# A recurrent mixer with one product per level and tokens on the output's partitions; weight tiles in two parts; jobs that go block by block

**Profile.** How to read it: one execution, slowest core, us unless ns; L and a number is a source line. 1 busy time by engine, 2 the same in 40 slices (tenths; PEclk the granted TensorE clock), 3 DMA queues, 4 the chain that set the end, 5 groups by cost and what they waited for, 6 DMA issues and landing times.

```text
span 3519.7 us, 54731 instructions
## 1 busy us (share of the span) xinstructions
PE 3227.1 (92%) x23328; PEld 3035.8 (86%) x23328; DVE 1974.5 (56%) x3582; ACT 1025.0 (29%) x1553; POOL 845.1 (24%) x388
## 2 busy tenths in 40 slices
PE   6899999898899968999999799988999998899997
PEld 5699989888888857999999688877999897799997
DVE  1386475356666642682854455525747563694863
ACT  2232232221111102332322355523323223332322
POOL 0122223321111102223233111121322331233232
PEclk8899999999999958999999999988999999899999
DMA  8133333211111101333322111112333312122121
GB/s 327 69 132 132 132 114 122 77 56 41 34 47 45 40 5 54 123 132 132 124 92 78 48 46 48 51 42 87 132 132 132 113 53 92 51 73 76 48 83 59
DMA packets 95714, 305.91 MB, mean 87 GB/s; under 512 B 11248, under 2 KB 19696, under 8 KB 94832
## 3 DMA queue, kind: packets, MB, share of 16 engines
q1 hardware_dynamic: 85104, 286.71, 23.0%
q10 hardware_dynamic: 10368, 15.70, 1.3%
HBM read 297.65 MB, written 4.72 MB: 86 GB/s over the span
## 4 chain that ended last, share of the span: by engine, by line
PE 84%; DVE 12%; ACT 2%; issue 1%; DMA 1%; SPq 0%; ACTq 0%; DVEq 0%
PE acc L430 55%; PE acc L447 10%; PE acc L413 3%; PE acc L459 3%; PE acc L502 2%; PE acc L634 2%; PE acc L635 2%; DVE hgrn_qf L1348 2%; PE acc L515 2%; PE acc L703 1%; PE acc L492 1%; DVE ffn_sq L1165 1%; DVE h_lo L1179 1%; DVE ffn_acc_v L1543 1%; DVE ffn_rstd L1153 1%; DVE ffn_acc_a L1543 1%
## 5 line engine op out<-in xcount | busy, mean ns | idle before, releaser
L405 POOL TENSOR_TENSOR w_lo<-w_raw,w_hi 128x1024 fp32r<-128x1024 f32 (+2 forms) x384 | 844.9, 2206 | 2637.4 <-ACT w_hi L815 2637.4
L430 PE MATMUL acc<-h_hi,w_hi 128*128 128x320 f32 x2816 | 891.2, 316 | 48.0 <-DVE h_lo L1179 48.0
L430 PE MATMUL acc<-h_lo,w_hi 128*128 128x320 f32 x2816 | 876.7, 311 | 0.0
L430 PE MATMUL acc<-h_hi,w_lo 128*128 128x320 f32 x2816 | 876.6, 311 | 0.0
L815 ACT ACTIVATE w_hi<-w_raw 128x1024 fp32r<-128x1024 f32 (+2 forms) x384 | 368.5, 964 | 815.9 <-DMA w_raw<-in_wall 393.4
L1543 DVE SCALAR_TENSOR_TENSOR ffn_acc_v<-acc,ffn_conv,ffn_acc_v 128x441 f32<-128x441 f32 (+3 forms) x880 | 541.2, 615 | 99.5 <-ACT ffn_acc_v L1090 99.5
L430 PEld LDWEIGHTS acc<-h_hi,w_hi 128*128 128x128 f32 x2816 | 534.1, 190 | 61.0 <-issue 30.6
L1543 DVE SCALAR_TENSOR_TENSOR ffn_acc_a<-acc,ffn_conv,ffn_acc_a 128x441 f32<-128x441 f32 (+3 forms) x880 | 542.3, 616 | 64.4 <-ACT ffn_acc_a L1090 54.5
L430 PE MATMUL acc<-g_hi,w_hi 128*128 128x320 f32 x1664 | 524.3, 315 | 24.8 <-DVE ffn_acc_a L1543 14.5
L430 PEld LDWEIGHTS acc<-h_lo,w_hi 128*128 128x128 f32 x2816 | 535.1, 190 | 0.0
L430 PEld LDWEIGHTS acc<-h_hi,w_lo 128*128 128x128 f32 x2816 | 534.4, 190 | 0.0
(11 more groups left out here) (190 smaller groups left out, 3623.4 us busy)
## 6 DMA issues: line engine op xcount, KB each, us to landing
w_raw<-in_wall SPq DMA_DIRECT2D x288, 512.0 KB, 4.0
mod_late<-in_wall SPq DMA_DIRECT2D x152, 512.0 KB, 3.3
mod_early<-in_wall SPq DMA_DIRECT2D x40, 512.0 KB, 8.0
w_raw<-in_wall SPq DMA_DIRECT2D x64, 256.0 KB, 2.9
w_raw<-in_wall SPq DMA_DIRECT2D x32, 384.0 KB, 3.0
box<-box_in ACTq DMA_DIRECT2D x2, 3008.0 KB, 16.4
x<-in_x SPq DMA_DIRECT2D x1, 2560.0 KB, 21.7
out_y<-pool_h SPq DMA_DIRECT2D x8, 320.0 KB, 3.0
```

What stands on the lines that cost most here:

```text
L405: nc.gpsimd.tensor_tensor(w_lo[j][:, 0:used], w_raw[j][:, 0:used], w_hi[j][:, 0:used].bitcast(F32), ALU.subtract).then_inc(lo_done, 1)
L430: mm = nc.tensor.matmul(result[j][:, c0:c1], w, h, start=(k == 0 and u == 0), stop=(k == nk - 1 and u == 2))
```

**Starting point.**

- median of 3 runs: 3514.69 us (3513.03 to 3518.75)
- the profiled execution: 3521.5 us, its span 3519.7 us
- TensorE busy: 3227.1 us (92%), 23328 records
- VectorE busy: 1974.5 us (56%)
- ScalarE busy: 1025.0 us (29%)
- GpSimd busy: 845.1 us (24%)
- mean granted clock of TensorE: 0.954 of 2.4 GHz

**Task.**

```python
q, iv, g, zf, zb = split(h @ w_in, 5)
f = lb + (1 - lb) * sigmoid(z);  k = 1 - f
state = exp(last) * state + einsum('sc,sv->cv', k * exp(last - cum), v)
out   = einsum('ts,sv->tv', scores, v) + einsum('tc,cv->tv', q * exp(cum), state)
# scores[t, s] = sum_c q[t,c] k[s,c] exp(cum[t,c] - cum[s,c]),  s <= t
o = rms_norm(o_fw + reverse(o_bw), norm_g) * silu(g);   y = o @ w_out
```

**Modification.** In the recurrent mixer the forward and the backward direction lie side by side in one tensor each (`f2`, `qq`, `kk`, `tot`). For a level, ScalarE copies the keys of both directions into one tensor in which the runs alternate between them (`cross` into one of two buffers `k_turns`), and TensorE makes one product per block with 128 columns, whose moving operand is read from `qq` in the same alternating runs by an access pattern (`crossed`). VectorE's update of the keys waits for the copy and its update of the queries for the product; levels 6 and 7 are put into `scores` by ScalarE (`blocks`). The output has tokens on the partitions: ScalarE sums squares by activations with a sum (`squares`), the reciprocal is that of 128 x 5 numbers, and five turns bring the normed output back (`output_turned`). ScalarE takes all five results of a head's projections, which use one accumulator, `result[0]`, instead of two; it also copies v and the turned keys. The steps of the next head's projections are spread over other places. Tiles with more than four blocks of weights are rounded and subtracted in two parts, and TensorE waits for the first part at block 0 and for the second at block 4. In `job` the blocks are the outer loop now.

The diff, cut to its core:

```diff
+SPLIT = KT // 2
+def parts_of(n):
+    nk = PLAN[JOBS[n]][3]
+    return [(0, nk)] if nk <= SPLIT else [(0, SPLIT), (SPLIT, nk)]
...
+        f2, qq, tot = [hg(n, 2 * U) for n in ("f2", "qq", "tot")]
+        kk = nc.alloc_sbuf_tensor_at("hgrn_kk", [P, 2 * T], F32, offset=g_base + 7 * unit)
+        kt = nc.alloc_sbuf_tensor_at("hgrn_kt", [P, 2 * T], F32, offset=g_base + 17 * unit)
...
+        def crossed(t, at, m):
+            base = t[:]
+            return bass.AP(tensor=base.tensor, offset=at, ap=[base.ap[0], (2 * m, P // (2 * m)), (T + m, 2), (1, m)])
...
+                for i, (a, b) in enumerate(parts_of(n)):
+                    cols = slice(a * P, b * P)
+                    pl.wait_ge(hi_done, SPLIT_BEFORE[n] + i + 1)
+                    nc.gpsimd.tensor_tensor(w_lo[j][:, cols], w_raw[j][:, cols], w_hi[j][:, cols].bitcast(F32),
+                                            ALU.subtract).then_inc(lo_done, 1)
...
-                pe.wait_ge(lo_done, n + 1)
                 if n >= SLOTS:
                     pe.wait_ge(job_used, n - (SLOTS - 1))
-                for c0, c1 in HALVES:
-                    for k in range(nk):
-                        if h_at is not None and c0 == 0:
-                            pe.wait_ge(h_ready, h_at + k + 1)
-                        wk = slice(k * P, (k + 1) * P)
+                for k in range(nk):
+                    if k in (0, SPLIT):
+                        pe.wait_ge(lo_done, SPLIT_BEFORE[n] + k // SPLIT + 1)
+                    if h_at is not None:
+                        pe.wait_ge(h_ready, h_at + k + 1)
+                    wk = slice(k * P, (k + 1) * P)
+                    for c0, c1 in HALVES:
...
+                    def level_of(h, level):
+                        bank = acc[1 if level % 2 else 2]
+                        if level == 0:
+                            pe.wait_ge(k_begun, h + 1)
+                        elif level == 1:
+                            pe.wait_ge(q_begun, h + 1)
+                            if h:
+                                pe.wait_ge(st_ready, h)
+                        else:
+                            pe.wait_ge(q_updated, LEVELS * h + level - 1)
+                            pe.wait_ge(masked, (LEVELS + 1) * h + level - 1)
+                        if level:
+                            pe.wait_ge(k_crossed, LEVELS * h + level)
+                        m = 1 << (level - 1) if level else 0
+                        for c in range(5):
+                            at = slice(c * P, (c + 1) * P)
+                            if level == 0:
+                                mm = nc.tensor.matmul(bank[:, at], k_sum[:, at], q[:, at], start=True, stop=True)
+                            else:
+                                mm = nc.tensor.matmul(bank[:, at], k_turns[level % 2][:, at], crossed(qq, c * P, m), start=True, stop=True)
+                        mm.then_inc(level_done, 1)
...
+                    steps(5 * KT)
+                    level_of(0, 0)
...
+                        steps(KT // 2)
+                        for level in range(1, LEVELS + 1):
+                            if level == 4 and h:
+                                output_turned(h - 1)
+                            if level == 6:
+                                if h:
+                                    pe.wait_ge(o_full, h)
+                                pe.wait_ge(job_used, n0 + 5 * h + 4)
+                                tokens(acc[3], v_t, 5).then_inc(v_turned, 1)
+                            level_of(h, level)
+                            steps(KT // 2)
+                        pe.wait_ge(k_updated, LEVELS * (h + 1))
...
+                        steps(3)
+                        pe.wait_ge(kt_ready, 2 * (h + 1))
+                        pe.wait_ge(masked, (LEVELS + 1) * (h + 1))
+                        for u, (side, c) in enumerate([(0, 0), (0, 1), (0, 2), (0, 4), (1, 3), (1, 2), (1, 1), (1, 4)]):
+                            mm = nc.tensor.matmul(acc[1][:, u * P:(u + 1) * P], kt[:, side * T + c * P:side * T + (c + 1) * P],
+                                                  v_tok[:, c * P:(c + 1) * P], start=True, stop=True)
                         mm.then_inc(ds_done, 1)
+                        if h + 1 < HEADS:
+                            level_of(h + 1, 0)
+                        steps(3)
                         pe.wait_ge(states_ready, h + 1)
                         for c in range(5):
                             at = slice(c * P, (c + 1) * P)
-                            terms = [(v_tok[:, at], scores[:, at])]
+                            terms = [(scores[:, at], v_tok[:, at])]
                             if c < 4:
-                                terms += [(states[:, c * P:(c + 1) * P], qf[:, at]),
-                                          (states[:, (4 + c) * P:(5 + c) * P], qb[:, at])]
+                                terms += [(qq[:, T + c * P:T + (c + 1) * P], states[:, c * P:(c + 1) * P]),
+                                          (qq[:, at], states[:, (4 + c) * P:(5 + c) * P])]
                             mm = product(acc[3][:, at], terms)
                         mm.then_inc(o_done, 1)
-                        head_norm(hd, acc[2])
-                        hd += 1
+                        steps(2)
...
+                    def take(h, part):
+                        n = n0 + 5 * h + part
+                        act.wait_ge(job_done, n + 1)
+                        if part in (0, 3):
+                            nc.scalar.activation((q if part == 0 else v_t)[:], result[0], ACT.Copy).then_inc(job_used, 1)
+                        elif part == 4:
+                            nc.scalar.activation(gates[h % 2][:], result[0], ACT.Sigmoid).then_inc(sig_done, 1)
+                        else:
+                            f = f2[:, (part - 1) * T:part * T]
+                            if part == 1 and h:
+                                act.wait_ge(q_updated, LEVELS * (h - 1) + 1)
+                            nc.scalar.activation(f, result[0], ACT.Sigmoid).then_inc(job_used, 1)
+                            act.wait_ge(job_used, n + 1)
+                            act.wait_ge(lb_sem, 3)
+                            at = (part - 1) * KT + h
+                            nc.scalar.activation(f, f, ACT.Identity, bias=lb[:, at:at + 1],
+                                                 scale=lb[:, 2 * KT + at:2 * KT + at + 1]).then_inc(f_ready, 1)
+                        ahead(n + 1)
...
+                    def cross(h, level):
+                        if level == 1:
+                            act.wait_ge(k_begun, h + 1)
+                        else:
+                            act.wait_ge(k_updated, LEVELS * h + level - 1)
+                        if h or level > 1:
+                            act.wait_ge(level_done, (LEVELS + 1) * h + level - 1)
+                        m = 1 << (level - 1)
+                        dst = k_turns[level % 2][:].rearrange("p (b h m) -> p b h m", h=2, m=m)
+                        nc.scalar.activation(dst, crossed_all(kk, m), ACT.Copy).then_inc(k_crossed, 1)
...
+                        cross(h, 2)
+                        if more:
+                            take(h + 1, 0)
+                        cross(h, 3)
+                        cross(h, 4)
+                        if more:
+                            take(h + 1, 1)
+                        cross(h, 5)
+                        cross(h, 6)
+                        if h:
+                            high_gated(h - 1)
+                        if more:
+                            take(h + 1, 2)
+                        act.wait_ge(v_turned, h + 1)
+                        nc.scalar.activation(v_tok[:], acc[3][:, 0:T], ACT.Copy).then_inc(v_ready, 1)
+                        cross(h, 7)
+                        blocks(h, 6)
+                        blocks(h, 7)
+                        if more:
+                            take(h + 1, 3)
+                        turned_keys(h)
+                        if more:
+                            cross(h + 1, 1)
+                            take(h + 1, 4)
...
+                    def update_k(h, level):
+                        m, nb, t, at = totals(level)
+                        dve.wait_ge(k_crossed, LEVELS * h + level)
+                        V.tensor_tensor(crossed_all(kk, m), crossed_all(kk, m), crossed_total(t, at, m), ALU.mult).then_inc(k_updated, 1)
+                        pair = t[:].rearrange("p (d x) -> p d x", d=2)[:, :, at:at + 2 * nb].rearrange("p d (b h) -> p d b h", h=2)
+                        out_at = sum(T >> i for i in range(1, level))
+                        new = tot[:].rearrange("p (d x) -> p d x", d=2)[:, :, out_at:out_at + nb]
+                        link(V.tensor_tensor(new, pair[:, :, :, 0], pair[:, :, :, 1], ALU.mult))
+                    def update_q(h, level):
+                        m, nb, t, at = totals(level)
```

(32 more changed lines are left out.)

300 lines of the change are left out of this document (148 added, 152 removed).

**Effect.** Run time went down by 4.3%.

The changed kernel takes 3364.97 us (median of 4 runs, 3362.22 to 3367.68) against 3513.87 us: ratio 0.9571, interval 0.9559 to 0.9583, 148.9 us less. The forecast was 3370 us, 145 us less.

A forecast was written before the change was run, and what follows sets the result against it. The recurrent layer was taken as bound by TensorE's count of products and waits at fixed places of each head. Layer 125 us plus loop order 22 less 2 for weights made 145 us, so 3370 us, range 3335 to 3430.

The forecast's parts named there:

- The count of products: Recurrent layer's levels: one product per level and block, 35 fewer at 0.222 us, 7.8 us less a head.
- The states: Output products' wait for six state updates: nothing, covered by next head's level 0 and three projection steps; uncovered 2.75 us.
- One accumulator: Head's projections: four of five changes of part cost nothing, the gate's drain 2.0 us.
- The fifth rival: Single accumulator: 40 changes of part waiting 4.5 us more each give 3550 us; chance 0.02 for slower.
- Lower clock and what I could not place: Each head of the recurrent layer: 1.5 us for lower clock after waits, plus 1.0 us unplaced.
- The last head: End of the recurrent layer: 23.8 us of levels, 1.9 ahead and 23.1 behind, 49 us against 81.
- The loop order: First job of each feed-forward stage: 5.6 us less in each of four layers, 22 us; other jobs unchanged.
- Weights in two parts: Weight tiles rounded in halves: costs nothing, except 2 us allowed for ScalarE in the attention layer.
- The jumps: Level products' moving operand read in jumps: 0 to 0.22 us a product, taken as 0; up to 8.9 us at level 1.
- The second: Rival: ScalarE's and VectorE's queues become the bound, three places a head slip 2 to 3 us, 3426 us; chance 0.2.
- The third: Rival: products of levels 1 and 2 take double because of the jumps, 18 us, 3388 us; chance 0.08.
- The fourth: Rival, better: gate wait and clock losses hidden, 51.1 us a head, 3340 us; chance 0.05.

The follow-up runs named there:

- the gate covered: Changed kernel with the last two projection steps of a head moved ahead of the output products: 3347.02 us, ratio 0.9521.
- the loop order alone: Kernel before with one edit, the blocks as the outer loop of `job`: 3505.16 us, ratio 0.9973.
- the keys copied twice: Changed kernel with ScalarE copying each level's keys twice, one copy behind the other: 3364.29 us, ratio 0.9569.
- the cover taken away: Changed kernel with level 0 of the next head and three projection steps behind the output products instead of ahead: 3391.09 us, ratio 0.9649.

**Why the prediction held, point by point.**

**The count of products.** Right, and shown twice. The prediction summed a head to 51.1 us of products; with every wait gone it takes 51.68 us with TensorE busy throughout (the gate covered). 35 products at 0.222 us were to be worth 7.8 us a head; putting them back makes a head 7.2 us longer (60.83 us from level 1 to level 1) and costs 65.4 us in all. (By the 0.215 us of the earlier trace rows the 70 products of before are 15.1 us, not 15.6.) By the prediction's own terms the 18.3 us that a head lost are 8.6 us of products (59.7 to 51.1), 7.8 of waits (9.8 to 2.0) and 2.5 of lower clock, less 0.6 that the jumps cost. Of the waits the experiments tried the one for the states; the largest, for totals (30.4 us in the earlier trace rows), was not tried by itself.

**The norm and the reciprocal.** The long reciprocal alone is worth 17.3 us in the changed kernel. What the products with ones and the waits beside them were worth by themselves was not tried.

**The states.** Right: no wait with the cover. Without it I gave 2.75 us a head; it is 4.2 in six of seven heads, since the products behind the wait run slower, and 2.6 in the one where they do not.

**One accumulator.** Right: four changes of part cost nothing, and the gate's was taken at 2.0 us: covering it saves 1.97 us in each of six heads (in the first head the wait for level 0 stands in its place, and the last has no steps). The fifth rival, that the accumulator turns it round, had nothing in the trace.

**Lower clock and what I could not place.** Too much: 1.5 and 1.0 us a head, but the granted clock is 1.00 over the whole head, and what is left beyond the count of 51.1 and the gate is 0.6 us. I had carried the 2.5 us of lower clock for 9.8 us of waits over to waits of 2 us. So a head takes 53.66 us and not 55.6. Seven heads are 13.6 us. The heads begin 62.4 us behind the start of the norm and not 61.4, so 12.6 us are left of it, and they make the 13 us by which the layer gained more than the 125 us of the sum. (The terms that lead to 759 us add up to 757.9 or, with 1.0 us for each of three takes, to 759.9.)

**The last head.** 49 us by the sum, 48.8 measured, but its parts differ: 5.1 us of waiting ahead of the levels instead of 1.9, and some 2.5 us less behind them. That they cancel is luck. The 5.1 us are ScalarE's sigmoid of the gate (0.70), VectorE's product with it (0.82) and the queries' two products, which take 1.76 and 1.88 us beside a subtraction on GpSimd and 0.81 each in the first head, where none runs:

```profile
747.03 0.81 DVE L1459 TENSOR_TENSOR hgrn_qq<-hgrn_q,hgrn_f 128x640 f32<-128x640 f32 x1
...
1125.70 3.07 POOL L445 TENSOR_TENSOR w_lo<-w_raw,w_hi 128x512 fp32r<-128x512 f32 x2 [10.30 <-ACT w_hi L879]
...
1125.88 1.76 DVE L1459 TENSOR_TENSOR hgrn_qq<-hgrn_q,hgrn_f 128x640 f32<-128x640 f32 x1
1127.57 1.88 DVE L1460 TENSOR_TENSOR hgrn_qq<-hgrn_q,hgrn_f 128x640 f32<-128x640 f32 x1
```

No run took the subtraction away.

**The loop order.** The step that failed: 5.6 us a stage, 22 us. In the traces of the loop order alone and of the changed kernel it is 10 and 14 us, and 9.0 us timed. The 1.2 us were misread: what starts at 717.96 is not the next job but the eighth block of the same one, for the 198 matmuls from there on are 33 steps, one more than the four jobs that follow have. The next job starts six matmuls later, at 718.94, and so 2.15 us behind the arrival of the seventh block at 716.79; 1411.08 is a seventh block's arrival too. The like distance in the feed-forward stages is now 2.2 to 3.5 us, with twelve matmuls instead of six, some of them at the lower clock. From 6.4 to 6.8 us before, that is some 15 us over the four first jobs; the stages gain less than that, and where the rest goes stays open.

**Weights in two parts.** Nothing in the feed-forward stages, as costed; the 2 us for the attention layer were wrong. The first comparison of traces showed just these 2 us, and the second trace of the kernel before took them away.

**The jumps.** I took 0 of 0 to 0.22 us a product. Measured: 0.10 us at level 1, 0.02 at level 2, nothing above, so some 0.6 us a head, 4 us over seven heads. The Trainium skill's rule in "SBUF — State Buffer", section "Door 1: The DMA port swizzle", named the right level, and the 4 us stay within the estimate by it, up to 8.9 us.

**Rivals.** The second, queues of ScalarE and VectorE that become the bound, is refuted for ScalarE by the keys copied twice. For VectorE it was nearer than the 25 to 30 us of work suggested: 4.15 us more in one place cost a head 2.1.

The third, the jumps at 18 us, had the mechanism at a quarter of its price. The fourth, gate wait and clock losses hidden, came half true: in heads that follow each other no clock was lost, but the gate's wait stayed, and without it (the gate covered) a head takes 51.68 us.

So the sum came out right in part because two errors offset each other: the layer gained about 13 us more than forecast, the loop order 8 to 13 less.

**What to carry to other kernels.**

Cost a change of a tightly ordered engine by its count of instructions, and then look for the few places where a result is needed as soon as it is made: filling the one left here with work that was already in the list was worth 18 us, two such places more 13. Compare waits only between like events (the same block's arrival, the same clock), and count the instructions behind a row to see which event it is. Take a second trace of the same kernel before explaining a difference of 2 us in a stage.

**What the runs showed of the hardware.**

- Float32 products of 128 columns that read every fourth or eighth element take twice as long (2.07 to 2.12 us for five against 1.03); every second element costs nothing (1.05), single elements in turn from two places half as much more (1.52).
- A wait of 2.36 us, with the cover taken away, was followed by products at a lower granted clock in six of seven heads (in the one shown 0.64, and 4.58 us instead of 2.82 for 13), and in one it was not (1.00; 3.00 us). A wait of 1.75 us at the end of each head of the changed kernel was not: the clock is 1.00 over the head, and 24 matmuls behind the wait take 3.59 us (911.50 to 915.09), as elsewhere in it.
- VectorE's products of two tensors of 128x640 took 1.76 to 1.92 us for the queries of the seven heads in which a GpSimd subtraction ran beside them, and 0.81 in the one in which none did.
